# Decode of a paged latent attention: page groups loaded by SP or gathered by GpSimd, rotary keys all gathered

## The edit

A group n from 19 on is "direct" unless n is a multiple of 4. Direct groups are loaded by SP, page by page (four transfers of 128 KB, page numbers read into registers), as soon as `pv_done` has reached n - 18; the others are gathered by GpSimd as before, behind the scores of step n - 8. Rotary keys of all groups from 8 on are gathered by GpSimd; in the stage before, SP still loads those of groups 1, 3, 5 and 7. The semaphores follow. 34 groups are direct and 11 gathered during decode.

```diff
+def direct(n):
+
+    return n >= NAT and n % 4 != 0
...
+def wait_pages(eng, e, n):
+
+    if direct(n):
+        ring = direct_ring(n)
+        eng.wait_ge(e["direct_in"][n % ring], 64 * sum(direct(x) for x in range(n % ring, n + 1, ring)))
+    else:
+        eng.wait_ge(e["raw_in"][n % 5], 16 * sum(not direct(x) for x in range(n % 5, n + 1, 5)))
...
 def turn_key_group(dve, e, n):
 
     s = n % NAT
-    dve.wait_ge(e["raw_in"][s], 16 * (n // NAT + 1))
+    wait_pages(dve, e, n)
...
 def gather_pages(nc, a, e, n):
     x = n - IN_FLIGHT
     if x >= 0:
-        nc.gpsimd.wait_ge(e["raw_in"][x % NAT], 16 * (x // NAT + 1))
+        wait_pages(nc.gpsimd, e, x)
...
+def load_pages(sp, a, e, regs, n):
+
+    sp.load(regs, e["pages"][0:1, 4 * n:4 * n + 4])
+    for j in range(4):
+        page = sp.snap(regs[j], min_val=0, max_val=a["cache_ckv"].shape[1] - 1)
+        sp.dma_start(e["raw_c"][32 * j:32 * (j + 1), n % NAT, :, :].rearrange("p a c -> p (a c)"),
+                     a["cache_ckv"][0, bass.ds(page, 1)].rearrange("o (p a) c -> (o p) (a c)", a=4)
+                     ).then_inc(e["direct_in"][n % direct_ring(n)], 16)
...
         @block.sync
         def _(sp):
             regs = [sp.alloc_register(f"page{j}") for j in range(4)]
-            for n in range(RAWR + 1, NG, 2):
-                sp.wait_ge(keys_done, (n - RAWR) // 2 + 1)
-                load_rotary(sp, a, e, regs, n)
+            for n in range(RAWR + 1, NG):
+                if n % 2:
+                    sp.wait_ge(keys_done, (n - RAWR) // 2 + 1)
+                if direct(n):
+                    sp.wait_ge(pv_done, n - NAT + 1)
+                    load_pages(sp, a, e, regs, n)
                 b = n // G
                 if n % G == 3 and b >= 2:
...
         @block.gpsimd
         def _(pool):
             for n in range(-S, NG, S):
-                for x in range(n + G, n + G + S):
+                for x in range(n + G, n + G + S, 4):
                     if NAT <= x < NG:
                         pool.wait_ge(scored, n // S + 1)
                         pool.wait_ge(pv_done, x - NAT + 1)
                         gather_pages(nc, a, e, x)
-                for x in range(n + AHEAD + S, n + AHEAD + 2 * S, 2):
+                for x in range(n + AHEAD + S, n + AHEAD + 2 * S):
                     if RAWR <= x < NG:
                         pool.wait_ge(keys_done, (x - RAWR) // 2 + 1)
                         gather_rotary(nc, a, e, x)
```

More of the change, by code:

```diff
@@ L1009, in decode_space @@
     e["raw_c"] = m("p5_rawc", [P, NAT, 4, KVL])
-    e["raw_in"] = [k["sem"](f"p5_raw_in{j}") for j in range(NAT)]
+    e["raw_in"] = [k["sem"](f"p5_raw_in{j}") for j in range(5)]
     e["raw_r_in"] = [k["sem"](f"p5_raw_r_in{j}") for j in range(RAWR)]
+    e["direct_in"] = [k["sem"](f"p5_direct_in{j}") if j in (1, 2, 3, 5, 6, 7, 10, 14) else None for j in range(16)]
+    e["first_r_in"] = k["sem"]("p5_first_r_in")
     e["q_rows"] = Map(nc, k["q_rows_at"])("p5_q_rows", [P, 2, KVL // 32, H * DECS])
@@ L1025, in key_slot, with direct_ring, wait_rotary @@
     return (n + S) % (2 * S)
+def direct(n):
+    return n >= NAT and n % 4 != 0
+def direct_ring(n):
+    return 8 if n % 2 else 16
+def wait_pages(eng, e, n):
[4 more added lines that the diff above has]
+        eng.wait_ge(e["raw_in"][n % 5], 16 * sum(not direct(x) for x in range(n % 5, n + 1, 5)))
+def wait_rotary(eng, e, n):
+    if n % 2 and n < RAWR:
+        eng.wait_ge(e["first_r_in"], 64 * RAWR // 2)
+    else:
+        eng.wait_ge(e["raw_r_in"][n % RAWR], 16 * (n // RAWR + (0 if n % 2 else 1)))
 def turn_key_group(dve, e, n):
     s = n % NAT
-    dve.wait_ge(e["raw_in"][s], 16 * (n // NAT + 1))
+    wait_pages(dve, e, n)
     return dve.transpose(e["kT"][:, key_slot(n)].rearrange("p a d w -> p (a d w)"),
@@ L1038, in turn_rotary @@
     for x in (n, n + 1):
-        dve.wait_ge(e["raw_r_in"][x % RAWR], (64 if x % 2 else 16) * (x // RAWR + 1))
+        wait_rotary(dve, e, x)
     s, x = n % RAWR, key_slot(n)
@@ L1058, in gather_pages @@
                                  bass.IndirectOffsetOnAxis(e["rows"][:, n:n + 1], 0),
-                                 bounds_check=32 * a["cache_ckv"].shape[1] - 1).then_inc(e["raw_in"][n % NAT], 16)
+                                 bounds_check=32 * a["cache_ckv"].shape[1] - 1).then_inc(e["raw_in"][n % 5], 16)
+def load_pages(sp, a, e, regs, n):
[5 more added lines that the diff above has]
+                     ).then_inc(e["direct_in"][n % direct_ring(n)], 16)
 def load_rotary(sp, a, e, regs, n):
@@ L1069, in load_rotary @@
                      a["cache_kr"][0, bass.ds(page, 1)].rearrange("o (p a) c -> (o p) (a c)", a=4)
-                     ).then_inc(e["raw_r_in"][s], 16)
+                     ).then_inc(e["first_r_in"], 16)
 def gather_rotary(nc, a, e, n):
```

## The computation

```python
def one_seq(args):
    pt, ql, qr, cn, kn = args
    ckv = jnp.concatenate([cache_ckv[layer, pt].reshape(past, KV_LORA), cn], axis=0)
    kr = jnp.concatenate([cache_kr[layer, pt].reshape(past, ROPE_DIM), kn], axis=0)
    return _latent_attention(ql[None], qr[None], ckv[None], kr[None], q_pos, k_pos)[0]

def _latent_attention(q_lat, q_rope, ckv, kr, q_pos, k_pos):
    scores = (jnp.einsum("bqhc,btc->bhqt", q_lat, ckv)
              + jnp.einsum("bqhr,btr->bhqt", q_rope, kr)) * MLA_SCALE
    p = jax.nn.softmax(jnp.where(k_pos[None, :] <= q_pos[:, None], scores, NEG_INF), axis=-1)
    return jnp.einsum("bhqt,btc->bqhc", p, ckv)
```

## Where the time went without the edit

| | before |
|---|---|
| median of 3 runs | 1393.76 us |
| the profiled execution's own time | 1392.3 us |
| its span | 1390.4 us |
| TensorE busy (share of the span) | 1345.2 us (97%) |
| VectorE busy | 834.7 us (60%) |
| ScalarE busy | 515.4 us (37%) |
| GpSimd busy | 244.2 us (18%) |
| page gathers by GpSimd, time on its engine | 64 at 1014 ns |
| the same, median from issue to landing | 6.0 us |
| VectorE idle before key transposes, for page gathers (426 to 600 us) | 27.0 us in 19 waits |

### Its profile

The page is one execution under the profiler, slowest core; times in us unless marked ns, Lnnn a source line. Parts: engine busy times, 40 slices in busy tenths (PEclk is TensorE's granted clock), DMA queues, the critical chain, the costliest instruction groups (busy, mean ns, idle before and its releaser), DMA issues.

```text
span 1390.4 us, 28032 instructions
## 1 busy us (share of the span) xinstructions
PE 1345.2 (97%) x11192; PEld 1197.0 (86%) x11192; DVE 834.7 (60%) x1615; ACT 515.4 (37%) x1102; POOL 244.2 (18%) x193
## 2 busy tenths in 40 slices
PE   7999999999998999989999999999999999999997
PEld 7999877777755666658999999999999999999785
DVE  4375357676686676555765776644444455567655
ACT  4221456666363333343343343443333342213100
POOL 3110027767452555201000000000000000000000
PEclk9999999999999999998999999999999999999999
DMA  7643020000292678693122121142333347442722
GB/s 243 199 145 120 1 91 2 1 1 1 80 302 89 213 239 283 201 380 130 46 64 77 49 84 54 46 125 91 98 119 93 103 141 253 163 179 78 264 92 75
DMA packets 108437, 174.37 MB, mean 125 GB/s; under 512 B 14002, under 2 KB 77298, under 8 KB 107028
## 3 DMA queue, kind: packets, MB, share of 16 engines
q1 hardware_dynamic: 98068, 136.92, 30.1%
q0 software_dynamic: 10240, 35.66, 7.8%
HBM read 138.49 MB, written 34.06 MB: 124 GB/s over the span
## 4 chain that ended last, share of the span: by engine, by line
PE 54%; DVE 0%; issue 0%; ACT 0%; DVEq 0%
PE ps L2462 37%; PE ps L2493 10%; PE ps L2527 6%; PE ps L2513 1%; DVE p_h L2835 0%; DVE p_h L2838 0%; DVE p_stats L2822 0%; DVE p_h L2818 0%; PE ps L2503 0%; DVE p_mv L2829 0%; ACT p_rt L2610 0%; DVE p_rs L2833 0%; DVE p_stats L2827 0%; DVE p_stats L2826 0%; DVE p_ve L2831 0%
## 5 line engine op out<-in xcount | busy, mean ns | idle before, releaser
L2462 PE MATMUL ps<-p_x,p_w 128*128 128x272 f32 x4032 | 508.7, 289 | 1.1 <-PEq L1993 0.7
L2462 PEld LDWEIGHTS ps<-p_x,p_w 128*128 128x128 f32 x4032 | 508.4, 189 | 1.5 <-issue 1.5
L2493 PE MATMUL ps<-p_uh,p_w 128*128 128x352 f32 (+1 forms) x576 | 141.9, 327 | 0.0
L2712 DVE TENSOR_TENSOR p_w<-p_sum,p_w 128x512 fp32r<-128x512 f32 x94 | 64.9, 691 | 119.3 <-ACT p_w L1920 119.1
L987 POOL TENSOR_SCALAR p_pr<-p_pr,p_rec 128x896 f32<-128x896 f32 (+3 forms) x64 | 109.6, 1721 | 140.7 <-DVE p_rec L951 140.6
L1920 ACT ACTIVATE p_w<-p_wr 128x512 fp32r<-128x512 f32 x96 | 60.1, 626 | 131.4 <-PE ps L2493 76.0
L2493 PEld LDWEIGHTS ps<-p_uh,p_w 128*128 128x128 f32 x576 | 101.8, 188 | 0.0
L1032 DVE STREAM_TRANSPOSE p_kT<-p_rawc 128x1024 f32<-128x1024 f32 x64 | 77.8, 1233 | 27.8 <-DMA p_rawc<-cache_ckv,p_rows 27.0
L2493 PE MATMUL ps<-p_ul,p_w 128*128 128x352 f32 (+1 forms) x288 | 94.4, 328 | 0.0
L2712 DVE TENSOR_TENSOR p_w<-p_wr,p_w 128x512 fp32r<-128x512 f32 x95 | 65.5, 689 | 38.6 <-ACT p_w L1920 38.0
L1057 POOL DMA_INDIRECT p_rawc<-cache_ckv,p_rows x64 | 64.9, 1014 | 78.1 <-issue 23.7
(11 more groups left out here) (338 smaller groups left out, 2449.9 us busy)
## 6 DMA issues: line engine op xcount, KB each, us to landing
p_wr<-w_in SPq DMA_DIRECT2D x48, 512.0 KB, 3.6
g_kept<-p_slots SPq DMA_DIRECT2D x48, 272.0 KB, 2.6
p_ring<-g_kept SPq DMA_DIRECT2D x16, 544.0 KB, 4.4
p_x<-x_kept SPq DMA_DIRECT2D x6, 1088.0 KB, 7.4
t_kept<-p_t_raw SPq DMA_DIRECT2D x16, 272.0 KB, 2.4
p_x<-t_kept SPq DMA_DIRECT2D x4, 1088.0 KB, 8.6
p_gy<-g_kept SPq DMA_DIRECT2D x8, 544.0 KB, 5.7
p_xs<-x_prompt SPq DMA_DIRECT2D x8, 512.0 KB, 4.3
```

Of the source, the lines that this page charges most:

```text
L2462: last = pe.matmul(ps[:, lo + z, 0:PW], w[:, q % NW, part, t, :], v[:, t, z * PW:(z + 1) * PW], start=(i in STARTS and t == 0 and n == 0), ...
L2493: last = pe.matmul(ps[:, BANK_OF[g % 8], 0:tn], w[:, q % NW, part, t, :], v[:, t0:t0 + tn], start=(t == 0 and z == 0), stop=(t == KH - 1 a ...
L2712: dve.tensor_tensor(w[:, q % NW, 1], w_source(e, q), f32(w[:, q % NW, 0]), ALU.subtract).then_inc(w_lo, 1)
```

## On the chip

The kernel now needs 1.1% more time.

The changed kernel takes 1407.43 us (median of 10 runs, 1405.43 to 1413.09) against 1392.91 us before (median of 10, 1386.79 to 1396.36): 14.5 us slower, ratio 1.0109, 95% interval 1.009 to 1.0128. The forecast was 1389.6 us.

The account below looks back on a forecast made before the run. TensorE was taken to bound decode, busy 168.65 of 180 us. Removing the 4.2 us stall, with little else moving, gave 1393.8 - 4.2 = 1389.6 us, range 1385.0 to 1397.0.

Parts of the forecast that it names:

- the bytes stay the same: Decode's loads: moving page loads from GpSimd gathers to SP was said to leave the bytes moved unchanged; no time given.
- waits through the keys: Decode: page loads matter only where TensorE waits through VectorE's key-making transposes, plainly once, costing about 4.2 us.
- the stall: Decode, scores of a new sequence at 546.66 us: 2.94 us idle plus 1.30 us slower first half, about 4.2 us, expected to go.
- SP's budget: SP's queue in decode: 24 page-wise loads a sequence, six groups at 1.85 us, 11.1 us of 21.9 us, which fits.
- The way to slower that was named: Decode: SP, waiting for value products, brings pages late or crowded, one more stall per two sequences: 1398.0 us; slower overall 0.18.

## Review

### Why the prediction was wrong

The prediction was 1389.6 us, faster by 4.2 us; measured were 1407.4 us, against 1392.9 before.

**The main cause of the loss is where SP's page transfers land.** Each writes 32 neighbouring partitions, where a gather writes all 128, and its packets take longer: 282 ns for 4096 bytes against 159 ns by the median, 279 against 200 ns by the mean. With nothing changed but this, each of the four pages of a group on every fourth partition, the kernel took 1396.0 us; with one transfer a group onto all 128 partitions, from neighbouring pages, 1387.7 us, both with packets of 159 ns. Spread over every second partition of one half it took 1406.9 us, with 275 ns. In the changed kernel the DMA engines were occupied 0.80 of decode instead of 0.67, for the same bytes.

**The step that failed was "the bytes stay the same".** It was used as if the load on the DMA engines stayed the same too. The 6656 packets of 4096 bytes in decode took 1822 us of engine time, where a kernel that changes the rotary keys alone has as many in 1333 us. The profile before had a hint: in the 10 us ahead of its stall the DMA engines showed a share of 0.96 at 328 GB/s, so there was no room for transfers that take longer per byte.

**How it reached TensorE was not foreseen either.** The prediction looked only for waits through the keys. Those did take place, 3.20 and 1.93 us instead of 2.94 us, and behind pages that GpSimd still gathers, not behind SP's. The larger part was TensorE's own instructions: four times a fetch of the next 16 KB of them came late and TensorE stood still in the middle of a group, 8.8 us together (1.2 us before). After each its clock fell to 1.2 GHz for 3.4 us, four times where decode had two such falls before; the two more are at most 3.4 us of the 5.1 us of longer busy time. In decode: 8.7 us more idle and 5.1 us more busy, the 13.8 us measured. The clock's part is not certain to come: with slow packets on every second partition of a half it fell once, and decode was 6.9 us longer than before instead of 13.8. That fetches come in time, or nearly, once the packets are short is shown: with one transfer onto all 128 partitions the longest such hole was 0.83 us, with pages on every fourth partition 1.15 us. Through which engine or queue position a fetch is held up is not.

**What was right.** Loading three groups of four by SP ahead of the scores does remove the stall: with one wide transfer a group, decode took 169.3 us instead of 176.5, and the kernel 0.21% less than before (4.6 us), close to the 4.2 us forecast. That closeness is in part luck: decode gained 7.2 us, 4.5 us of idle time and 2.7 us of busy time, the latter with no fall of the clock where there had been two. That run takes its pages from fixed places in one transfer a group, so it is not a finished kernel. With the page table's pages in four transfers on every fourth partition the kernel took 1396.0 us against 1392.3, so no run shows a gain for page-by-page loads.

**SP's budget.** Six groups of 1.85 us in a sequence of 21.9 us were said to fit. They did: four page transfers took 2.03 us, and VectorE never waited for a page of SP's. But the margin was thin: with the odd rotary keys left on SP as well, 40 transfers a sequence took 28.6 us and the kernel 1427.1 us.

**The way to slower that was named,** SP bringing pages late for 1398.0 us, has the sign but neither the size nor the cause: SP was not late in issuing. Starting direct loads no earlier than gathers took 1417.2 us, so crowding by an early start was not the cause.

### What to carry to other kernels

When a transfer is cut into pieces, look at which partitions each piece writes, not only at its bytes: a page per 32 neighbouring partitions cost 1.8 times the time per packet by the median and 1.4 times by the mean, and with the slower packets gathers took longer and instruction fetches came later. Spreading each piece over both halves of the partitions, at a step of four, took most of that away with the same number of transfers. In a profile, a hole marked "issue" inside a run of identical instructions, with a DMA share near 1, points to late instruction fetches; and before giving loads to one queue, add up its issue time a period, here about 0.46 us a page-wise transfer and 0.5 us a group.

### What the runs showed of the hardware

- Packets of 4096 bytes onto 32 neighbouring partitions, or onto 32 of one half of the partitions at a step of two, take 282 and 275 ns by the median (279 both by the mean); onto 32 at a step of four over both halves 159 ns (mean 199).
- Slow packets of one queue slow another's: gathers, unchanged in themselves, went from 159 to 256 ns. The Trainium skill (DMA: Bandwidth & Descriptors, "Back-pressure in remote DMA") says for transfers between cores that a stalled write also stalls the other queues of its engine; these runs agree for loads from memory, in effect, though they do not show the mechanism.
- A DMA-heavy stretch can stop TensorE without touching its data: four holes of 1.5 to 3.0 us, each ending 1.3 to 1.6 us after a 16 KB instruction fetch, and each followed by 3.4 us at 1.2 GHz. They lie multiples of 256 instructions apart, which is what one fetch brings.
